# A recurrent layer on eight cores: the pass over the preceding half sequence, rebuilt token-major with 16-step chunks

### What is the reference?

```python
def hybrid_layer(x, ...):
    h = rms_norm(x, norm1_g)
    proj = h @ w_in                          # 1024 -> u_a 1024, v_a 1024, x_b 512, g_a 1024, g_b 1024
    y_a = gmlp_mixer(u_a, v_a, ...)          # layer norm of gelu(v), masked 128x128 mixing in a block
    y_b = s5_mixer(x_b, ...)                 # 32 groups, 16 channels -> 64 complex states, scan over time
    merged = sigmoid(g_a) * (y_a @ w_branch_a) + sigmoid(g_b) * (y_b @ w_branch_b)
    x = x + merged @ w_out
    h2 = rms_norm(x, norm2_g)
    return x + (silu(h2 @ w_ffn_gate) * (h2 @ w_ffn_up)) @ w_ffn_down     # hidden 2816
# final rms_norm. In s5_mixer the state h_t = a * h_(t-1) + B u_t runs through the whole sequence
# (a, B complex, per group; h is carried from one stretch of frames to the next).
```

### What was edited?

The preceding stage is built anew; the eight own tiles keep their work.

- 32 blocks instead of 8 tiles. The raw float32 rows are transposed on TensorE; the norm's gain is folded into w_in's x_b columns and its scale by token into the eviction of x_b, which is now token-major (tokens on the partitions, 512 channels in the row). GpSimd scales no rows.
- The trip through xt_d is gone there: the steps of a chunk lie in eight blocks' rows, and TensorE transposes 128 columns (8 steps of 16 channels) at a time. Chunks have 16 steps: two matmuls with different matrices add up in one bank (`R3b` and `R3`), so there are 16 units with one bank instead of 32 with two, and half as many chunks are summed; the swap of halves is done once at the end.
- ScalarE evicts the transposed rows, x_b and the turned chunks.
- VectorE makes a larger map (two MR of 16 powers); the output powers `Om` and the stretch powers `Pc`, `Ps` go from VectorE to GpSimd.
- The first own tile takes `v_block` 0 to 3 into its own order, and the second tile's four v blocks are done at its end instead of after the first output projection. The casts and loads are put in another order accordingly.

```diff
-FIRST_ORDER = (("f", 0), ("R", 1), ("f", 1), ("R", 2), ("f", 2), ("R", 3), ("f", 3), ("f", 4), ("Y", 0), ("Y", 1),
-               ("Y", 2), ("f", 5), ("Y", 3), ("sp", 0), ("sp", 1), ("sp", 2), ("sp", 3))
+FIRST_ORDER = (("v", 0), ("v", 1), ("sw", 0), ("v", 2), ("R", 0), ("f", 0), ("v", 3), ("R", 1), ("f", 1), ("R", 2), ("f", 2),
+               ("R", 3), ("f", 3), ("Y", 0), ("f", 4), ("Y", 1), ("sp", 0), ("f", 5), ("Y", 2), ("sp", 1), ("Y", 3),
+               ("sp", 2), ("sp", 3))
+STEP = {
+    5: (("U", 0), ("U", 1)),
+    6: (("U", 2), ("U", 3)),
+    8: (("MR", 0),),
+    9: (("MR", 1),),
+    10: (("bias", 0),),
+    12: (("S", 0), ("U", 4), ("S", 1), ("U", 5)),
...
+    16: (("S", 8), ("S", 9), ("KT", 4), ("KT", 5)),
+    17: (("S", 10), ("S", 11), ("KT", 6), ("KT", 7), ("U", 12), ("U", 13)),
+    18: (("S", 12), ("U", 14), ("S", 13), ("U", 15)),
+    19: (("xB", 0), ("S", 14), ("xB", 1), ("S", 15), ("xB", 2), ("xB", 3)),
+}
@@ pe_program
+        def prev_columns(n):
...
+            for k in range(8):
+                t = pe.transpose(out=bank(("T", n, k // 4))[:, k % 4 * 128:(k % 4 + 1) * 128],
+                                 in_=xb2[:, n // 4 % 2, n % 4, k * 128:(k + 1) * 128], identity=ident_f)
+            t.then_inc(E_T, 1)
+        def prev_input(n):
...
+            for k in range(8):
+                t = pe.matmul(bank(("X", n)), hT_ring[:, n % 4, k, :], wBg[:, k, :], start=(k == 0), stop=(k == 7))
+            t.then_inc(E_X, 1)
+        def prev_chunks(u):
...
+            for gi in range(8):
+                t = pe.transpose(out=bank_bf(("U", u))[:, gi * 128:(gi + 1) * 128],
+                                 in_=X_prev[i % 2][:, 8 * q + gi, :, :].rearrange("p s h -> p (s h)"), identity=ident_bf)
+            t.then_inc(E_U, 1)
+        def prev_states(u):
...
+            for gi in range(8):
+                g = 8 * q + gi
+                o = bank(("S", u))[:, gi * 64:(gi + 1) * 64]
+                pe.matmul(o, R3b[:, g, :], U_prev[:, g, 0:64], start=True, stop=False)
+                t = pe.matmul(o, R3[:, g, 0:128], U_prev[:, g, 64:128], start=False, stop=True)
+            t.then_inc(E_R, 1)
+        for k in range(NSTEP + 4):
+            if k < NSTEP:
+                for n in (2 * k, 2 * k + 1):
+                    prev_columns(n)
...
+            for what, u in STEP.get(k, ()):
+                extra(what, u)
+            if 1 <= k <= NSTEP:
+                for n in (2 * k - 2, 2 * k - 1):
+                    prev_input(n)
@@ act_program
+        def columns_out(n):
...
+            a.activation(out=hT_ring[:, n % 4, :, :].rearrange("p k t -> p (k t)"),
+                         in_=ps[:, r:r + 2, :].rearrange("p a b -> p (a b)"), func=AF.Copy).then_inc(A_T, 1)
+        def input_out(n):
...
+            a.activation(out=X_prev[i % 2][:, :, st, :].rearrange("p (q j) h -> p q j h", j=4),
+                         in_=bank(("X", n)).rearrange("p (j h q) -> p q j h", j=4, h=16), func=AF.Copy,
+                         scale=rs_p[:, n % 8:n % 8 + 1]).then_inc(A_X, 1)
@@ dve_program
+        for half in range(2):
+            for part in range(2):
...
+                more(v.tensor_tensor(out=tm4, in0=by_steps(X1), in1=by_state(Pr, r), op=M))
+                tt_(m, by_steps(X2), by_state(Pi_, r), M)
+                v.tensor_tensor(out=m, in0=m, in1=tm4, op=A).then_inc(V_mr, 1)
...
-        for hf in range(2):
-            gs = slice(16 * hf, 16 * hf + 16)
-            more(v.tensor_copy(out=Om[:, gs, 0:16], in_=Z1[:, gs]))
-            for k in range(1, 9):
...
-            v.memset(e4, 0.0).then_inc(V_om, 1)
@@ pool_program
-            for b in range(3):
...
-                g.tensor_scalar(out=hb[:, b, :], in0=xb2[:, i % 2, b, :], scalar1=rs_n[:, b:b + 1], scalar2=None,
-                                op0=ALU.mult).then_inc(P_hb, 1)
+        for k in range(NSTEP):
+            prev_rstd(k)
...
+            if 3 <= k <= 6:
+                convert((("d", 0, 0), ("d", 0, 1), ("d", 0, 2), ("d", 1, 0))[k - 3])
+            if k == 9:
+                g.wait_ge(V_mr, 4)
+                cast(0, ("wB",))
...
+            if 10 <= k <= 13:
+                hf, j = divmod(k - 10, 2)
+                output_powers(hf, range(1 + 4 * j, 5 + 4 * j))
...
         for b in range(4):
             norm(n_norm1(0, b))
-        g.wait_ge(E_x, 4 * NTILES)
-        cast(0, ("f", 0), ("f", 2))
+        g.wait_ge(V_pc, 1)
+        stretch_powers()
+        g.memset(mark, 0.0).then_inc(P_pc, 1)
+        g.wait_ge(E_kt, 8)
+        g.wait_ge(A_O, 1)
+        cast(0, ("v", 0), ("v", 1), ("f", 0))
+        g.wait_ge(S_k, 32)
+        cast(0, ("f", 1))
```

More of the change, by code:

```diff
@@ L22 @@
 NSPLIT = 2
-NU = 3
-LEAD = 4
+NBLK = 32
+NSTEP = 16
+NUNIT = 16
 SLOTS = ([(("f", h), 4096) for h in range(6)]
@@ L197, in Ye @@
         return homes(tt)[1].get([32, 64], BF16)
[L199 to L203, removed]
+    AL = Alloc(arena, act_off)
+    X_prev = [AL.get([32, 8, 16], BF16) for _ in range(2)]
+    U_prev = Alloc(arena, nb_off).get([32, 128], BF16)
+    hT_ring = Alloc(arena, hTa_off).get([4, 8, 128], BF16)
     AL = Alloc(arena, hTb_off)
@@ L412, in build_program, with count_v, count_extra @@
[L412 to L417, removed]
+    def count_v(tt, b):
+        for h in range(2):
+            count_bank(("v", tt, b, h), A_v, 8 * tt + 2 * b + h + 1)
+    def count_extra(what, u):
+        if what == "U":
+            count_bank(("U", u), A_U, u + 1)
+        elif what == "S":
+            count_bank(("S", u), V_s, s_prev(u, 2))
+        elif what == "MR":
+            for i in range(8):
+                if u == 0:
+                    count_bank(("MR", i), A_Rd, i + 1)
+                else:
+                    count_bank(("MR", 8 + i), A_R, 9 + i)
+        elif what == "bias":
@@ L423, in build_program @@
+    count_load(("wB", 0), E_x, 4)
     count_v_loads(0)
[L424 to L427, removed]
     for what, k in FIRST_ORDER:
         if what == "R":
-            count_R(NTILES, k)
+            count_R(0, k)
         elif what == "f":
@@ L434, in build_program @@
             count_bank(("Y", 0, k), A_y, k + 1)
+        elif what == "v":
+            count_v(0, k)
+        elif what == "sw":
+            for j in range(2):
+                count_bank(("sw", j), V_s, s_start(2))
         else:
             count_sp(0, k)
+    for b in range(4):
+        count_v(1, b)
     count_glu(0)
@@ L468, in build_program @@
             elif what == "v" and tt < LAST:
-                for h in range(2):
-                    count_bank(("v", tt + 1, b, h), A_v, 8 * (tt + 1) + 2 * b + h + 1)
+                count_v(tt + 1, b)
             elif what == "xB" and tt < LAST:
-                count_xB(NTILES + tt + 1)
+                count_xB(tt + 1)
         for fc in range(6):
@@ L535, in slot @@
     def slot(key):
-        return ring[:, load_no[key] % NRING, :]
+        return ring[:, (load_no[key] + NRING - 1) % NRING, :]
     def w_at(key, b=512):
@@ L590, in store @@
                            in_=xb2[:, tt % 2, b, :]).then_inc(S_o[b], 16)
-        for b in range(4):
-            load_prev(0, b)
+        sync.dma_start(out=ident_f, in_=c_ident_f[:, :]).then_inc(L_idf, 16)
+        for n in range(4):
+            load_prev(n)
+        sync.dma_start(out=kbc, in_=k_bc[:, :, :]).then_inc(L_bc, 16)
+        for n in range(4, 8):
+            load_prev(n)
         sync.dma_start(out=ident_bf, in_=c_ident_bf[:, :]).then_inc(L_id, 16)
[L595 to L598, removed]
         sync.dma_start(out=wstage, in_=k_ws[:, :, :]).then_inc(L_ws, 16)
@@ L822, in cast @@
                 g.dma_start(out=slot(key)[:, 0:size], in_=w_f[s, :, 0:size]).then_inc(landed[key][0], 16)
[L824 to L849 removed]
+        n_gen = 0
@@ L858, in pool_program @@
         for b in range(4):
             norm(n_norm1(1, b))
+        for b in range(4):
+            v_rstd(1, b)
         cast(0, ("glu",))
@@ L892, in pool_program @@
                 cast(1, ("u", 0))
-            if tt < LAST:
+            if tt == 0:
+                cast(tt, ("u", 1))
+            elif tt < LAST:
                 for b in range(4):
-                    if tt < 2 and b == 3:
+                    if tt == 1 and b == 3:
                         cast(tt, ("u", 1))
@@ L973, in R @@
             pe.wait_ge(L_u[i % 2], 16 * (i // 2 + 1))
+            if i == 0 and q == 0:
+                pe.wait_ge(A_Rd, 8)
             for gi in range(8):
@@ L1059, in pe_program @@
-        for k in range(-LEAD - 1, 0):
-            preceding(k)
-            if k == -3:
-                pe.wait_ge(V_mr, 1)
-                for u in range(8):
-                    free(("MR", u))
+        def prev_columns(n):
+            free(("T", n, 0))
+            free(("T", n, 1))
+            pe.wait_ge(L_x[n // 4 % 2][n % 4], 16 * (n // 8 + 1))
+            for k in range(8):
+                t = pe.transpose(out=bank(("T", n, k // 4))[:, k % 4 * 128:(k % 4 + 1) * 128],
```

(118 more changed lines are left out.)

670 lines of the change are left out of this document (318 added, 352 removed), and 3 rows, old and new, of the table STEP.

### What does the profiler show before the change?

The page is one execution under the profiler, slowest core; times in us unless marked ns, Lnnn a source line. Parts: engine busy times, 40 slices in busy tenths (PEclk is TensorE's granted clock), DMA queues, the critical chain, the costliest instruction groups (busy, mean ns, idle before and its releaser), DMA issues.

```text
span 2080.0 us, 33500 instructions; the slowest of 8 cores (2058.3 to 2080.0 us)
## 1 busy us (share of the span) xinstructions
PE 1920.7 (92%) x10788; PEld 920.6 (44%) x10788; DVE 1129.2 (54%) x2064; ACT 643.5 (31%) x1111; POOL 250.2 (12%) x403
## 2 busy tenths in 40 slices
PE   2597585989999999999999999999999999999998
PEld 1264242434444444444444444444444444444443
DVE  7886777354464627481647355643657173825422
ACT  6583230411323132421432143323241234113211
POOL 6671010100111000100100011000100011000000
PEclk9799798989999999999999999999999999999999
DMA  8979788698679777536653567445654565364333
GB/s 229 207 187 225 201 163 192 122 200 221 226 216 216 201 226 242 162 119 206 203 203 126 178 223 203 146 159 203 202 172 141 191 225 176 110 204 160 139 127 130
DMA packets 123223, 383.89 MB, mean 185 GB/s; under 512 B 42672, under 2 KB 67632, under 8 KB 91696
## 3 DMA queue, kind: packets, MB, share of 16 engines
q1 hardware_dynamic: 107216, 333.77, 48.5%
q0 software_dynamic: 6480, 43.26, 13.4%
q10 hardware_dynamic: 9360, 4.72, 0.9%
HBM read 359.43 MB, written 62.13 MB: 203 GB/s over the span
## 4 chain that ended last, share of the span: by engine, by line
PE 81%; DMA 10%; DVE 3%; issue 2%; ACT 2%; POOL 0%; SPq 0%; DVEq 0%; ACTq 0%; POOLq 0%
PE ps L1024 27%; PE ps L1011 15%; PE ps L1194 14%; PE ps L1154 5%; PE ps L1128 5%; DMA xt_d<-arena 4%; PE ps L940 3%; PE ps L948 3%; PE ps L1135 2%; DMA arena<-w_f 2%; DMA arena<-norm_g 2%; PE ps L1001 1%; DMA arena<-x_prev 1%; DMA w_d<-arena 1%; PE ps L1182 1%
## 5 line engine op out<-in xcount | busy, mean ns | idle before, releaser
L1024 PE MATMUL ps<-arena 128*128 128x512 bf16 (+2 forms) x2848 | 623.5, 379 | 6.3 <-DMA arena<-w_f 3.5
L1024 PEld LDWEIGHTS ps<-arena 128*128 128x128 bf16 x2848 | 275.4, 98 | 329.9 <-issue 14.7
L1011 PE MATMUL ps<-arena 128*128 128x512 bf16 x1536 | 342.8, 382 | 5.7 <-DVE arena L1712 5.3
L1194 PE MATMUL ps<-arena 128*128 128x512 bf16 x1320 | 286.2, 379 | 0.0
L1214 ACT ACTIVATE arena<-arena 128x1024 bf16<-128x1024 f32 (+1 forms) x164 | 169.6, 1034 | 213.8 <-DVE arena L1849 132.9
L1011 PEld LDWEIGHTS ps<-arena 128*128 128x128 bf16 x1536 | 149.2, 98 | 185.0 <-issue 15.2
L1448 ACT ACTIVATE arena<-ps 128x512 f32<-128x512 f32 x176 | 104.2, 597 | 405.1 <-PE ps L1024 372.2
L798 POOL TENSOR_TENSOR arena<-arena 128x1 f32<-128x1 f32 x160 | 52.6, 329 | 1398.0 <-ACT arena L1214 1206.6
L1912 DVE TENSOR_TENSOR arena<-arena,ps 128x512 bf16<-128x512 f32 x176 | 119.6, 686 | 166.8 <-PE ps L1024 152.2
L1194 PEld LDWEIGHTS ps<-arena 128*128 128x128 bf16 x1320 | 128.7, 98 | 154.1
L1921 DVE TENSOR_TENSOR arena<-arena,ps 128x512 f32<-128x512 f32 x64 | 40.0, 683 | 265.0 <-PE ps L1194 260.5
(11 more groups left out here) (149 smaller groups left out, 1972.1 us busy)
## 6 DMA issues: line engine op xcount, KB each, us to landing
arena<-w_d SPq DMA_DIRECT2D x184, 1024.0 KB, 6.3
arena<-w_f POOLq DMA_DIRECT2D x33, 1024.0 KB, 13.1
w_d<-arena SPq DMA_DIRECT2D x24, 1024.0 KB, 11.8
arena<-w_d SPq DMA_DIRECT2D x34, 512.0 KB, 4.9
arena<-x_prev SPq DMA_DIRECT2D x32, 512.0 KB, 11.5
arena<-x_own SPq DMA_DIRECT2D x32, 512.0 KB, 6.6
out<-arena SPq DMA_DIRECT2D x32, 512.0 KB, 2.9
arena<-w_d SPq DMA_DIRECT2D x14, 768.0 KB, 6.0
```

The costliest lines, as they stand in the source:

```text
L1011: t = pe.matmul(bank(key), w[:, k, i * 128:(i + 1) * 128], hTa[:, k, :], start=(k == 0), stop=(k == 7))
L1024: t = pe.matmul(bank(key)[:, t0:t1], w[:, k, ff * 128:(ff + 1) * 128], hTb[:, k, t0:t1], start=(k == 0), stop=(k == 7))
L1194: t = pe.matmul(bank(("d", tt, h, b)), act[:, f, b * 128:(b + 1) * 128], w[:, fi, :], start=(f == 0), stop=(f == NF - 1))
```

### What were the times without the change?

| | us |
|---|---|
| time, median of 3 runs (lowest to highest) | 2085.33 (2082.07 to 2093.11) |
| profiled execution, span of its slowest core (core 6) | 2080.0 |
| spans of its eight cores | 2058.3 to 2080.0 |
| TensorE busy in the span | 1920.7 |
| VectorE, ScalarE, GpSimd busy | 1129.2, 643.5, 250.2 |

### What was predicted before the run?

TensorE bounds the own tiles, but not the first fifth of the span, where a chain of small steps delays the start state. 2085 - 50 (earlier swap) + 10 (late casts) - 10 (moved blocks) = 2035 us, range 2005 to 2066 us.

### Did it help?

Slower: a run takes 0.95% more time than it did.

| | kernel before | changed kernel |
|---|---|---|
| time, median of 11 runs each (us) | 2086.48 | 2106.86 |
| ratio to before, 95% interval | | 1.0095 (1.0068 to 1.0121) |
| span of the slowest core in the profile (us) | 2080.0 | 2106.3 |
| TensorE busy (us) | 1920.7 | 1944.7 |
| VectorE, ScalarE, GpSimd busy (us) | 1129.2, 643.5, 250.2 | 1066.1, 653.8, 221.2 |

The change makes the kernel slower by about 20 us.

A forecast was written before the change was run, and what follows sets the result against it.

The forecast's parts named there:

- the preceding stage is a chain of small steps and that the change can win there: Before the first own tile: small steps with DRAM trips of 24 and 31 us; start-state swap about 50 us earlier than 250.
- the preceding stage ends at about 175 us, and that TensorE's work hardly changes: Preceding stage: VectorE's tables to about 125 us, its units and scalings to about 175; TensorE's work nearly unchanged.
- ScalarE's price of a block, about 2.9 us, and half of VectorE's sums: Preceding stage: evictions 1.03 and 0.60, square 1.06, 92 us for 32 blocks; 16 VectorE units fall away, 42 us.
- the weights of the first tile can be cast only when the tables have left the ring: First tile's weights share the ring with the tables; swap at about 200 us, eight casts in line give back about 10.
- the v blocks moved fill a wait, worth 10 us: First own tile: the four v blocks moved there fill a wait of TensorE, gaining 10 us.
- From the second tile on all is as before: Own tiles from the second on: no change from the kernel before.
- The way to the other side: GpSimd's small operations delay block norms; with late casts first merge at 346 us, time 2095 us; chance of slower 0.04.

### Why was the prediction wrong?

Forecast was 2035 us, faster by 50; measured was 2106.86 us, slower by 20 (ratio 1.0095, interval 1.0068 to 1.0121). **The main cause is the four v blocks of the second tile, which the change moved ahead of the first tile's gate and merge. With them alone put back, and all the rest of the change kept, the kernel took 2077.39 us: 29.5 us less by the medians, and 0.6% under the kernel before (0.9936, 0.9915 to 0.9958).** A v block is the matmuls of 128 tokens with the v columns of w_in and what follows them (GELU, statistics, norm); the gate (`glu`) and the merge are the steps behind the first tile's projections. Of the 72 us between forecast and outcome about 40 are these blocks (10 us of gain forecast, 29.5 us of loss measured), about 15 the size of the gain in the preceding stage, and about 16 what the late casts of the weights give back. So even with the blocks put back the time stays above the forecast.

- *That the preceding stage is a chain of small steps and that the change can win there.* Right. TensorE's swap of the start state, from which the first own tile goes on, moved from 247.5 to 212.5 us (medians of eight cores). The step was sized at 50 us and gave 35.
- *That the preceding stage ends at about 175 us, and that TensorE's work hardly changes.* Both missed. VectorE's last sum ended at 191.4 us (median), although its tables were done by 107 us on core 0 (forecast 125) and ScalarE was busy for 131 us up to 190 us (forecast 145): VectorE waited 33.7 us for TensorE's results. TensorE was busy for 24.0 us more in all (1944.7 in place of 1920.7), of which the float32 transposes of the raw rows alone take 36.4 us on core 0 where the bf16 ones before had taken 24.5 (core 6, up to 190 us), and it waited 30.0 to 35.3 us for those rows from DRAM, a wait that the prediction put at nothing. How much of the missing 15 us each of the two makes stays open.
- *ScalarE's price of a block, about 2.9 us, and half of VectorE's sums.* Right in sum: 1.01 + 0.70 (forecast 0.60) + 1.06 us with the read of 0.19 make 3.0 us, and the sums fell from 82.9 to 40.1 us.
- *That the weights of the first tile can be cast only when the tables have left the ring.* Right as a mechanism: the first four casts go out at 189 us. **But what this gives back was set at 10 us and measured 26 us**: from swap to the end of the first tile's projections (six matrices, f0 to f5) the kernel before took 57.2 us, the changed one 83.3 us. Of the eight matrices that the first tile's v blocks and projections need, the kernel before had issued five between 44 and 208 us, ahead of its swap; the changed kernel issues none before 189 us. It leaves the DMA engines nearly idle from 150 to 190 us (shares 0.03, 0.01, 0.10, 0.00 in steps of 10 us on core 0) and then has eight matrices to bring and eight to write back, the own rows and the trip through xt_d in one stretch, with a DMA share of 0.98 over 100 us. Moving four casts ahead inside that stretch made the kernel slower (ratio 1.0157 in place of 1.0095). Putting ScalarE's four squares of the second tile later, so that they no longer hold up the first tile's v blocks, brought 1.7 us at the end of the projections and no time: the next cast then waited 31.6 us for the write-back of the matrix in its slot. That the full DMA engines are the limit there is argued from these two runs and the shares, and not shown: no run cast weights in the idle 40 us, because their slots hold the tables.
- *That the v blocks moved fill a wait, worth 10 us.* **This step failed, with the wrong sign.** It counted TensorE's matmuls alone. A v block also needs rows turned by SyncE's DMA transposes, weights loaded again, and for each of four a GELU, a square, sums, a norm on GpSimd and a scaling, one after the other, since all use one buffer (ScalarE's GELUs of the four start 5.8 us apart). None of it had been in the way of the gate before. Now ScalarE turns to the gate's GELU only after the fourth, at 340 us on core 0, although the transfer that brings its rows back from DRAM was issued at 309 us and takes 9.6 us, and GpSimd casts glu and the merge weights only after the fourth norm, at 336 to 342 us by core. TensorE's last wait before the gate is for that cast, 16.8 to 19.8 us. Gate and merge start 22 and 21 us later than in the kernel before. Moving the casts of glu and two merge matrices alone ahead of the norms brought only 3 us: on core 4 the gate then waited 11.4 us for ScalarE, and the v blocks 32.7 us for their weights in place of 10.1, so the order of the casts alone does not mend it. Which of the engines' parts costs how much was not set apart. At the old place, after the output projection, the blocks had covered a wait for the gate and up weights: with them back TensorE waited 1.2 us for those, without them 8.8 us. Not all of the delay before the gate is theirs: with them back 26.5 us still pass between the end of the projections and the gate, where it was 17.1 us before and 48.2 us with the whole change; ScalarE then waits 20.3 to 24.4 us for the gate's rows from DRAM (11.1 to 15.6 us before).
- *From the second tile on all is as before.* Right: from the first tile's down matmuls to the end 1582.8 and 1582.6 us (medians of the cores; 1584.8 and 1589.0 us on the slowest).
- *The way to the other side*, late casts with a merge at 346 us and 2095 us in all, was near in its outcome: the merge started at 353.4 us. But its reason, GpSimd's small operations holding up the block norms, is not what did it: ScalarE waited 5.0 us for those norms in all, and the preceding stage's last input matmuls start at 162 us (median of the cores), while in the kernel before the last result of such matmuls left for DRAM at 192 us.

With the measured sizes the sum closes: -35.0 at the swap, +26.1 from there to the end of the projections, +31.1 to the gate, and +2.4 from there to the down matmuls (although 14 us of v matmuls have left that stretch) make +24.6 us at that point (medians of the cores of one profile each); the timed runs have +20.4.

The page "DMA: Bandwidth & Descriptors" of the Trainium skill, section "Issuing engines are not separate DMA queues", says that transfers started by different engines run on the same 16 DMA engines and interleave. The runs agree: when GpSimd issued the projections' casts earlier, SyncE's loads of x_own landed 16 us later (the last square that waits for them starts at 265 in place of 249 us), and when it issued the casts of glu earlier, SyncE's four transposes took 28.5 us in place of 6.4 us.

### What carries over to other kernels?

Before moving work into an idle stretch of TensorE, follow it through every engine that it touches: a block that costs 3.5 us of matmuls brought 5.8 us on the chain of the other engines and stood in four in-order programs ahead of the critical step. A stage made shorter pays only if what the next stage needs has been fetched by then; count the bytes that were hidden behind the old stage, and look at the DMA share of each stretch before and after. And where the DMA engines are full, as here from 190 to 290 us, ask which transfer lands later when another is issued earlier: here it was the rows that ScalarE and TensorE waited for.

### What did the runs show of the hardware?

- ScalarE evicted 128x1024 float32 from PSUM in 1012 ns and 128x1024 bf16 in 1026 ns: the type of the source made hardly any difference.
- Four DMA transposes that took SyncE 6.4 us to issue in the changed kernel took it 28.5 us on the same core beside three casts issued at 284 to 297 us.
- In the changed kernel (core 0) TensorE's granted clock was 0.98 of full speed from 230 to 250 us, where it was busy for 16.9 of 20 us, and 0.57 from 250 to 270 us, where it was busy for 5.9 us: a mean near the lower of its two levels of 1.2 and 2.4 GHz. The 32 projection matmuls at 240 us took 7.07 us, those behind the wait, at 265 us, 8.68 us, so the waits of the first tile cost clock as well as time.
